# Turning LayerNorm rows with transposing DMAs instead of TensorE in an eight-core encoder layer

## The diff under test

Tiles 8 to 15 of the first LayerNorm and all eight own tiles of the second are turned by `dma_start_transpose` on the sync queue, from the row buffer straight into `hT` and `h2T`. The TensorE transposes and ScalarE copies of these tiles are gone. VectorE's next write to a row buffer now waits for the DMA that reads it to land, and TensorE's projections wait for the DMA instead of the copy. The sync queue's loads of `x`, loads of the bias tables and stores of `x1` are placed anew between the transposes. The arithmetic stays the same.

```diff
@@ -345,6 +345,8 @@
     z_in = [sig("z_in%d" % i) for i in range(8)]
     z_out = [sig("z_out%d" % i) for i in range(8)]
     row_in = [sig("row_in%d" % i) for i in range(2)]
+    h_in = sig("h_in")
+    h2_in = [sig("h2_in%d" % i) for i in range(2)]
     o_out = [sig("o_out%d" % i) for i in range(2)]
 
     p_const = sig("p_const")
@@ -372,7 +374,6 @@
     a_sbf = sig("a_sbf")
     a_sq = sig("a_sq")
     a_ss = sig("a_ss")
-    a_h2 = sig("a_h2")
     a_sg = sig("a_sg")
 
     v_const = sig("v_const")
@@ -626,19 +627,29 @@
         s.wait_ge(pe_tr.h, pe_tr.at("xc", 1, 15))
         x_load(10)
         x_load(11)
-        for T in range(12, 16):
-            s.wait_ge(v_ln.h, v_ln.at("b", T - 4 if T < 14 else T - 2))
-            x_load(T)
-
-        for ga in range(4):
-            if ga == 0:
-                s.wait_ge(pe_ds.h, pe_ds.at("h", 3, 1))
-            elif ga == 1:
-                s.wait_ge(v_ln.h, v_ln.at("b", 15))
-            else:
-                s.wait_ge(v_add.h, v_add.at(ga - 2, 15, 1))
+
+        def h_turn(T):
+            s.wait_ge(v_ln.h, v_ln.at("b", T))
+            h_in.inc(s.dma_start_transpose(out=hT[T // 4][:, :, (T % 4) * 128:(T % 4 + 1) * 128], in_=hrow[:]), T, by=16)
+
+        def btab_load(ga):
             for h in range(4):
                 btab_in[ga % 2][h].inc(s.dma_start(out=btab[ga % 2][:, h, :], in_=biasd[ga * 4 + h]), ga, by=16)
+
+        for T in range(8, 14):
+            h_turn(T)
+            if T in (8, 9):
+                x_load(T + 4)
+            elif T in (12, 13):
+                x_load(T + 2)
+        s.wait_ge(pe_ds.h, pe_ds.at("h", 3, 1))
+        btab_load(0)
+        h_turn(14)
+        h_turn(15)
+        btab_load(1)
+        for ga in range(2, 4):
+            s.wait_ge(v_add.h, v_add.at(ga - 2, 15, 1))
+            btab_load(ga)
         s.wait_ge(a_mod.h, a_mod.at("T2"))
         mod_out[1].inc(s.dma_start(out=mscr[32:64, :], in_=modT[32:64, :]), "all", by=16)
         s.wait_ge(mod_out[1].h, mod_out[1].at("all"))
@@ -664,9 +675,31 @@
         S2_in.inc(s.dma_start(out=S2bc[:], in_=mod_row(4)), "row", by=16)
         s.wait_ge(v_o.h, v_o.at("fin", 7, 3))
         SH2_in.inc(s.dma_start(out=SH2bc[:], in_=mod_row(3)), "row", by=16)
-        for T in range(8):
+
+        def x1_store(T):
             s.wait_ge(v_x1.h, v_x1.at("b", T))
             x1_out[T].inc(s.dma_start(out=zscr[T * 128:(T + 1) * 128, :], in_=x1[T]), "x1", by=16)
+
+        def h2_turn(T):
+            s.wait_ge(v_h2.h, v_h2.at("d", T))
+            h2_in[T % 2].inc(s.dma_start_transpose(out=h2T[:, :, T * 128:(T + 1) * 128], in_=h2row[T % 2][:]), T, by=16)
+
+        x1_store(0)
+        x1_store(1)
+        x1_store(2)
+        h2_turn(0)
+        h2_turn(1)
+        x1_store(3)
+        h2_turn(2)
+        h2_turn(3)
+        x1_store(4)
+        x1_store(5)
+        h2_turn(4)
+        x1_store(6)
+        h2_turn(5)
+        x1_store(7)
+        h2_turn(6)
+        h2_turn(7)
         s.wait_ge(a_mod.h, a_mod.at("T3"))
         mod_out[2].inc(s.dma_start(out=mscr[80:96, :], in_=modT[0:16, :]), "all", by=16)
         s.wait_ge(mod_out[2].h, mod_out[2].at("all"))
@@ -725,7 +758,7 @@
                     once(a_h, "xc", T // 4, 14)
                     once(v_h, "xc", T // 4, 15)
                 else:
-                    once(a_h, "x", T, 1)
+                    once(h_in, T)
 
         def unit(kind, *arg, lo=0, hi=16):
 
@@ -821,19 +854,6 @@
                 for c in range(6):
                     x_chunk(0, c, *range(4))
 
-        def ln_tr(T):
-            pe.wait_ge(v_ln.h, v_ln.at("b", T))
-            for hf in range(2):
-                if T > 8:
-                    pe.wait_ge(a_h.h, a_h.at("x", T - 1, hf))
-                else:
-                    pe.wait_ge(a_h.h, a_h.at("xc", 1, 14))
-                    pe.wait_ge(v_h.h, v_h.at("xc", 1, 15))
-                for c8 in range(8):
-                    c = hf * 8 + c8
-                    mm = pe.transpose(psb[5 + hf][:, c8 * 128:(c8 + 1) * 128], hrow[:, c * 128:(c + 1) * 128], ident_b[:])
-                pe_tr.inc(mm, "hrow", T, hf)
-
         def k_tr(gr, tg):
             pe.wait_ge(v_nk.h, v_nk.at("h", gr, tg))
             if tg == 1 or gr > 0:
@@ -888,12 +908,8 @@
                 k_ds(gr - 1, 1)
             unit("I", gr, 4)
             unit("I", gr, 5)
-            if gr > 0:
-                ln_tr(6 + 2 * gr)
             unit("I", gr, 6)
             unit("I", gr, 7)
-            if gr > 0:
-                ln_tr(7 + 2 * gr)
 
         unit("K", 0, 1, 0)
         unit("K", 0, 1, 1)
@@ -907,9 +923,7 @@
         k_ds(3, 1)
         for T in range(8, 12):
             unit("V", 0, T)
-        ln_tr(14)
         unit("Q", 0, 0, 0)
-        ln_tr(15)
         unit("Q", 0, 0, 1)
         unit("K", 0, 3, 0)
         unit("K", 0, 3, 1)
@@ -951,8 +965,6 @@
             was = (ga, T) if pair == 1 else before_a(ga, T)
             if was is not None:
                 pe.wait_ge(a_pt.h, a_pt.at(*was, 1 - pair))
-            else:
-                pe.wait_ge(a_h.h, a_h.at("x", 15, 1))
             for hd in range(2):
                 pe.wait_ge(a_exp.h, a_exp.at(ga, T, 2 * pair + hd))
                 for jb in range(5):
@@ -1196,34 +1208,20 @@
         wo(3, 3)
 
 
-        def h2_tr(T):
-            pe.wait_ge(v_h2.h, v_h2.at("d", T))
-            for hf in range(2):
-                if T > 0:
-                    pe.wait_ge(a_h2.h, a_h2.at(T - 1, hf))
-                for c8 in range(8):
-                    c = hf * 8 + c8
-                    mm = pe.transpose(psb[6 + hf][:, c8 * 128:(c8 + 1) * 128], h2row[T % 2][:, c * 128:(c + 1) * 128], ident_b[:])
-                pe_tr.inc(mm, "h2", T, hf)
-
         for nb in (1, 2):
             for T in range(4, 8):
                 wo(nb, T)
         wo(3, 4)
         wo(3, 5)
-        h2_tr(0)
         wo(3, 6)
         wo(3, 7)
-        h2_tr(1)
         wo(0, 4)
         wo(0, 5)
         wo(0, 6)
-        h2_tr(2)
         wo(0, 7)
-        h2_tr(3)
-
-        pe.wait_ge(a_h2.h, a_h2.at(3, 1))
-        after = {2: 4, 3: 5, 4: 6, 5: 7}
+
+        for T in range(4):
+            pe.wait_ge(h2_in[T % 2].h, h2_in[T % 2].at(T))
         for n_, (j, th_) in enumerate(F1):
             i = (j // 2) % 3
             if th_ == 0 and j % 2 == 0:
@@ -1235,13 +1233,12 @@
             else:
                 pe.wait_ge(v_z1.h, v_z1.at("m", *WO[31 if n_ == 1 else 28]))
             if n_ == 6:
-                pe.wait_ge(a_h2.h, a_h2.at(7, 1))
+                for T in range(4, 8):
+                    pe.wait_ge(h2_in[T % 2].h, h2_in[T % 2].at(T))
             for part in range(2):
                 for kc in range(16):
                     mm = pe.matmul(ps[b_ + part], slot8[2 * i + part][:, kc, c0:c0 + 128], h2T[:, kc, th_ * 512:(th_ + 1) * 512], start=kc == 0, stop=kc == 15)
                 pe_unit.inc(mm, "f1", j, th_, "gu"[part])
-            if n_ in after:
-                h2_tr(after[n_])
             if ada_quarter(j, th_) is not None:
                 nb, lo = ada_quarter(j, th_)
                 unit("A", nb, lo=lo, hi=lo + 4)
@@ -1344,10 +1341,6 @@
             if tg == 0 and c == 0:
                 a.wait_ge(v_mod.h, v_mod.at("sc1"))
             a_h.inc(act(hT[tg][:, c, :], ps[chunk_bank(tg, c)], AF.Identity, scale=modfm[:, 16 + c:17 + c], bias=modfm[:, c:c + 1]), "xc", tg, c)
-
-        def h_half(T, hf):
-            a.wait_ge(pe_tr.h, pe_tr.at("hrow", T, hf))
-            a_h.inc(act(hT[T // 4][:, hf * 8:(hf + 1) * 8, (T % 4) * 128:(T % 4 + 1) * 128], psb[5 + hf].rearrange("p (c t) -> p c t", c=8), AF.Copy), "x", T, hf)
 
 
         def h_tanh(gr, tg, hh):
@@ -1413,9 +1406,6 @@
             tables_exp()
             h_ln(gr, 0)
             h_ln(gr, 1)
-            if gr > 0:
-                h_half(6 + 2 * gr, 0)
-                h_half(6 + 2 * gr, 1)
             h_i(gr, 6)
             h_i(gr, 7)
             h_exp(gr, 0)
@@ -1423,9 +1413,6 @@
                 x_rstd(8 + 2 * gr)
                 x_rstd(9 + 2 * gr)
             h_exp(gr, 1)
-            if gr > 0:
-                h_half(7 + 2 * gr, 0)
-                h_half(7 + 2 * gr, 1)
 
 
         def proj(kind, ga, *arg):
@@ -1452,11 +1439,7 @@
         x_rstd(14)
         x_rstd(15)
         proj("V", 0, 10)
-        h_half(14, 0)
-        h_half(14, 1)
         proj("Q", 0, 0, 0)
-        h_half(15, 0)
-        h_half(15, 1)
         proj("K", 0, 3, 0)
         proj("V", 0, 12)
         proj("V", 0, 14)
@@ -1681,11 +1664,6 @@
             a.wait_ge(a_ss.h, a_ss.at("x1", T))
             rstd(nmt[T][:], mvt[T][:, 1:2], sdt[T][:], 1.0 / D, "x1", T)
 
-        def h2_copy(T):
-            for hf in range(2):
-                a.wait_ge(pe_tr.h, pe_tr.at("h2", T, hf))
-                a_h2.inc(act(h2T[:, hf * 8:(hf + 1) * 8, T * 128:(T + 1) * 128], psb[6 + hf].rearrange("p (c t) -> p c t", c=8), AF.Copy), T, hf)
-
         def silu(n_):
             j, th_ = F1[n_]
```

(12 more changed lines are left out.)

## The computation

```python
for layer in range(DEPTH):
    mod = c_act @ w_ada[layer] + b_ada[layer]
    shift1, scale1, gate1, shift2, scale2, gate2 = [m[:, None, :] for m in jnp.split(mod, N_MOD, axis=-1)]
    h = _layernorm(x) * (1.0 + scale1) + shift1
    mix = _token_mixer(h, w_in[layer], rel_bias[layer], attn_norm_g[layer],
                       lower_bounds[layer], gnorm_g[layer], w_o[layer])
    x = _layernorm(ALPHA * x + gate1 * mix, ln1_g[layer], ln1_b[layer])
    h = _layernorm(x) * (1.0 + scale2) + shift2
    x = _layernorm(ALPHA * x + gate2 * _swiglu(h, w_ffn_in[layer], w_ffn_out[layer]),
                   ln2_g[layer], ln2_b[layer])
```

## The kernel as it stood

| | |
|---|---|
| time, median of 3 runs | 1978.65 us (1978.17 to 1979.08) |
| span of the profiled execution, slowest core (core 1) | 1977.9 us |
| spans of the eight cores | 1970.5 to 1977.9 us |
| TensorE busy (matmul) | 1808.6 us, 91% |
| VectorE busy | 846.3 us, 43% |
| ScalarE busy | 602.1 us, 30% |
| GpSimd busy | 177.3 us, 9% |
| chain that ended last, by engine | PE 74%, DMA 12%, DVE 6%, issue 3%, ACT 3% |

### One profiled run, no edit

The page is one execution under the profiler, slowest core; times in us unless marked ns, Lnnn a source line. Parts: engine busy times, 40 slices in busy tenths (PEclk is TensorE's granted clock), DMA queues, the critical chain, the costliest instruction groups (busy, mean ns, idle before and its releaser), DMA issues.

```text
span 1977.9 us, 32784 instructions; the slowest of 8 cores (1970.5 to 1977.9 us)
## 1 busy us (share of the span) xinstructions
PE 1808.6 (91%) x12284; PEld 987.0 (50%) x12284; DVE 846.3 (43%) x1419; ACT 602.1 (30%) x1225; POOL 177.3 (9%) x330
## 2 busy tenths in 40 slices
PE   0167999999999999998989999999999999999997
PEld 0154666575766566554444444444444444444443
DVE  2025664688888836665787000100100000023068
ACT  2025461566667646663346000000000000000000
POOL 2101010101010020100010100110000001000000
PEclk9978999999999999999999999999999999999999
DMA  9999643476846296649793695764554456775676
GB/s 194 167 207 214 129 95 75 71 124 105 154 75 99 44 155 102 98 77 213 235 180 117 107 149 86 123 105 71 107 85 65 68 82 111 160 155 116 120 196 208
DMA packets 67418, 249.38 MB, mean 126 GB/s; under 512 B 8032, under 2 KB 8512, under 8 KB 61888
## 3 DMA queue, kind: packets, MB, share of 16 engines
q0 software_dynamic: 46080, 167.79, 53.6%
q1 hardware_dynamic: 21184, 79.50, 12.5%
HBM read 391.91 MB, written 23.12 MB: 210 GB/s over the span
## 4 chain that ended last, share of the span: by engine, by line
PE 74%; DMA 12%; DVE 6%; issue 3%; ACT 3%; another core or an unknown queue 1%; SPq 1%; POOL 0%; DVEq 0%; ACTq 0%; POOLq 0%
PE pp_S L1241 15%; PE pp_ps L1241 15%; PE pp_ps L792 9%; PE pp_ps L788 8%; PE pp_S L1256 4%; PE pp_H L1256 4%; DMA sb_slot<-w_ada 4%; PE pp_ps L1256 3%; PE pp_S L788 2%; PE pp_S L792 2%; PE pp_H L959 2%; PE pp_S L947 2%; DMA sb_xb<-xs 2%; DMA sb_x1p<-xs 2%; DMA sb_half<-w_in 1%
## 5 line engine op out<-in xcount | busy, mean ns | idle before, releaser
L1241 PE MATMUL pp_S<-sb_h2T,sb_half 128*128 128x512 bf16 x1408 | 312.8, 380 | 6.6 <-ACT sb_h2T L1300 6.6
L1241 PE MATMUL pp_ps<-sb_h2T,sb_half 128*128 128x512 bf16 x1408 | 311.0, 379 | 0.0
L788 PE MATMUL pp_ps<-sb_hT,sb_half 128*128 128x512 bf16 x1104 | 254.8, 383 | 2.1 <-DVE sb_hT L1763 2.1
L1241 PEld LDWEIGHTS pp_S<-sb_h2T,sb_half 128*128 128x128 bf16 x1408 | 137.4, 98 | 171.8 <-issue 9.5
L1241 PEld LDWEIGHTS pp_ps<-sb_h2T,sb_half 128*128 128x128 bf16 x1408 | 136.9, 98 | 163.9
L788 PEld LDWEIGHTS pp_ps<-sb_hT,sb_half 128*128 128x128 bf16 x1104 | 104.9, 99 | 117.2 <-issue 6.8
L792 PE MATMUL pp_ps<-sb_half,sb_hT 128*128 128x256 bf16 x1344 | 160.2, 273 | 0.0
L2165 DVE TENSOR_TENSOR sb_actT<-sb_sgb,pp_S 128x512 bf16<-128x512 f32 x44 | 30.2, 687 | 261.4 <-PE pp_S L1241 261.4
L2165 DVE TENSOR_TENSOR sb_actT<-sb_sgb,pp_ps 128x512 bf16<-128x512 f32 x44 | 30.2, 687 | 260.9 <-PE pp_ps L1241 260.9
L792 PEld LDWEIGHTS pp_ps<-sb_half,sb_hT 128*128 128x128 bf16 x1344 | 128.6, 98 | 14.9
L1256 PE MATMUL pp_H<-sb_ringE,sb_actT 128*128 128x512 bf16 x528 | 129.5, 379 | 0.0
(11 more groups left out here) (212 smaller groups left out, 2352.8 us busy)
## 6 DMA issues: line engine op xcount, KB each, us to landing
sb_half<-w_f POOLq DMA_DIRECT2D x88, 512.0 KB, 12.7
sb_slot<-w_ada POOLq DMA_DIRECT2D x64, 512.0 KB, 16.4
sb_half<-w_in POOLq DMA_DIRECT2D x64, 512.0 KB, 16.1
sb_ringE<-w_f POOLq DMA_DIRECT2D x44, 512.0 KB, 10.1
sb_xb<-xs SPq DMA_DIRECT2D x16, 1024.0 KB, 18.7
sb_slot<-w_o POOLq DMA_DIRECT2D x20, 512.0 KB, 20.6
sb_adaR<-w_adam POOLq DMA_DIRECT2D x16, 512.0 KB, 10.2
sb_x1p<-xs SPq DMA_DIRECT2D x8, 1024.0 KB, 13.7
```

The lines of the kernel that those rows point to most:

```text
L788: mm = pe.matmul(bank, w[:, kc, c0:c0 + 128], hT[tg][:, kc, :], start=kc == 0, stop=kc == 15)
L1241: mm = pe.matmul(ps[b_ + part], slot8[2 * i + part][:, kc, c0:c0 + 128], h2T[:, kc, th_ * 512:(th_ + 1) * 512], start=kc == 0, stop=kc == 15)
```

## Timing with the edit

The kernel now needs 1.3% more time.

The kernel became slower. The median of four runs is 2004.57 us (1991.17 to 2013.60), against 1978.41 us for the kernel before measured beside it (1977.02 to 1979.08). The ratio is 1.0128, with a 95% interval of 1.009 to 1.0167. The runs spread over 22 us, where those of the kernel before spread over 2 us. Some runs, of the kernel before too, have a lower granted TensorE clock on four or all eight cores and take 34 to 320 us longer; all times and ratios here leave them out. The profiled execution is the shortest of the four, so its trace shows only the part of the loss that all cores share.

A forecast was written before the change was run, and what follows sets the result against it. TensorE was taken as the limit around both changed places, unless rows arrive late. Minus 11.7, plus 5.8, plus 1 gave about minus 5 us: 1973.5 us, between 1962 and 1994.

The forecast's parts named there:

- the price of one transposing DMA: Both LayerNorms: one 512 KB turn estimated at 7 us, from plain transfers of 1,024 KB (7.7 us) and 320 KB (4.9 us).
- priced the second LayerNorm at 1 us: Second LayerNorm: VectorE paces the rows; the seventh feed-forward unit starts at 1089 instead of 1087.9, about 1 us later.
- 11.7 us gained: First LayerNorm: two tiles' transposes and a copy wait leave TensorE's queue, 3.9 us in each of three head groups.
- 5.8 us given back on the last two tiles: First LayerNorm, tiles 14 and 15: one row buffer makes turns serial; landing at 339.2, where the first reader started at 333.4.
- a gain of 6 us: First LayerNorm's net: minus 11.7 us from TensorE's queue, plus 5.8 us on tiles 14 and 15, leaves minus 6 us.
- The strongest way to the other side: Turns land only after 15 us, in small pieces: last two tiles give back 21.8 us, second LayerNorm 9; kernel about 1998.

## Afterwards

### Why the prediction was wrong

The prediction was 1973.5 us, 5 us faster than before; the kernel took 2004.57 us. The step that failed is the price of one transposing DMA (a turn). It was set at a constant 7 us, between the landings of plain transfers of 320 KB (4.9 us) and 1,024 KB (7.7 us).

1. **A turn has no constant price; this is the main cause of the loss.** Alone, a turn of one 128x2048 row buffer landed 4.3 us after its issue, better than forecast. Beside loads of feed-forward weights the first turn of the second LayerNorm landed after 48.8 us. A turn is 2,080 packets of 0.25 KB. In 10 us of that stretch the turn's queue and the weight queue each sent 444 packets, those of the weights with 3.6 KB each, and the turn ended when three weight loads did. Holding two of these loads back, with turns and stores as they were, brought the longest landing down to 22.9 us and the kernel from 1.0128 to 1.0025 times the kernel before. That run shows that the weight loads are the cause; that they hold a turn back by packets taken in turn is read from the counts.

2. **The forecast put no queue beside the turn.** It priced the second LayerNorm at 1 us, because VectorE paces the rows. After the change VectorE was itself made to wait: the first turn held one of the two row buffers, the third row had to wait 28.86 us for it, and TensorE sat idle for 37.92 us ahead of the feed-forward. From the first row to the seventh feed-forward unit, the first that needs all eight tiles, it now took 18.7 us longer (medians of the eight cores). With the DMA turns of the second LayerNorm alone, the kernel measured 1.0158 times before, the whole loss.

3. **The first LayerNorm came out as forecast, but partly by luck.** Expected were 11.7 us gained by transposes and copies that leave TensorE's queue (three groups of 3.9 us, whose parts of 0.9, 1.54 and 1.4 us add up to 3.8), and 5.8 us given back on the last two tiles, which share one row buffer; a gain of 6 us. With the turns of the first LayerNorm alone the kernel took 1967.00 us against 1973.25, a gain of 6.3 us (ratio 0.9969, 0.9956 to 0.9982). Both terms were too large, and they cancel. In the traces of the full change the gain up to the row of tile 14 was 9.3 us, by the medians of the cores, and 0.7 us was given back on the last two tiles, where a turn took 4.3 us and not 7. A term that the forecast hadn't took some more: after a wait of 3.65 us for the last turn the granted clock was 0.72 over 6 us, between the 1.2 and the 2.4 GHz level, and the 16 matmuls of that projection took 5.30 us instead of 3.62. At the first row of the second LayerNorm 6.3 us were left. In the first LayerNorm too some turns took long, up to 15.0 us from issue to landing, but VectorE waited only 1.5 us for them in all.

4. **The strongest way to the other side was named, and came near in time.** It was a turn of 15 us because of small packets, with a kernel of 1998 us, and 0.30 was given to a slower kernel. But that sum put 21.8 us of the loss on the first LayerNorm's last tiles and 9 us on the second. The runs showed the reverse, a gain in the first and the whole loss in the second. Small packets alone didn't bring 15 us: a turn with nothing beside it landed in 4.3 us. The 48.8 us came with large packets in another queue.

5. **The trace of one execution shows half of the loss, and the other half is explained only in part.** The profiled execution was 12.3 us longer by the median of its cores, while the medians of the runs differ by 26 us. In a second trace of the same kernel one core was late: its first two turns took 59.81 us together against 47.91 on the core beside it, and it ended 12.3 us after that core. With TensorE kept busy through most of the gap the kernel still took 2004.89 us, and its late core again had slow turns (57.78 us against 45.12). So an idle TensorE isn't what makes these two cores late. Why a turn's packets were recorded with 0.25 us on one core and 0.03 us on another is open, and so is whether every late core of the untraced runs has this cause.

The Trainium skill says in "Advanced Engine Details and Errata", section "X-Bar Transpose (TRN2)", that transposing DMAs on this chip are as fast as regular ones. Here the trace shows less even without company: 0.52 MB in 4.3 us, where a plain store of 1 MB from the same queue landed in 4.4 us. Beside other traffic the measured 48.8 us decides.

### What to carry to other kernels

Before work is moved to a DMA of small packets, look at what the other queues send in that very stretch, and count packets, not bytes: here small packets shared the engines one for one with weight packets fourteen times their size. Put such DMAs where the bulk loads are idle, or hold the bulk loads back, and don't let a buffer that paces another engine hang on them. A time from one trace isn't the kernel's time when the cores differ from run to run.

### What was not expected of the hardware

- Two queues shared the engines one packet for one: 444 and 444 packets in 10 us, with 1.62 MB and 0.11 MB. On a late core of another trace it was 203 and 575.
- A transposing DMA of a 128x2048 bf16 buffer is 2,080 packets (0.52 MB) and landed in 4.3 us alone and in 48.8 us beside weight loads.
- The sync queue was held while the turns were under way. The issue of the first two turns took 48.4 us, and the store of `x1` placed behind them went out only at 1037.98 us.
- A turn's packets were recorded with 0.03 us each on one core and 0.25 us on another in the same execution.
